# Score terms of the short tiles summed in PSUM by twelve 64-column products instead of by the vector engine

## The chip, the cores and the metric

The kernel runs on one core of a Trainium2 chip. The metric is the device time of one execution in microseconds (us), taken as the median of several runs. PE is TensorE (PEld its weight loads), DVE is VectorE, ACT is ScalarE, POOL is GpSimd, SP is the engine that only starts transfers here.

## What is computed

The reference is one inference step of a two-layer decoder trunk for a prompt of 512 new tokens and 8 sample sequences of 4 tokens. The second layer holds an attention with three branches: compressed keys, selected key blocks, and a window. The change touches only the branch over compressed keys, and of that only the prompt's queries. Cut to it:

```python
s_c = jnp.einsum('btghd,bngd->btghn', qf, k_cmp) * scale          # 31 compressed keys
p_c = masked_softmax(s_c, (cmp_end[None, None, :] <= t)[:, :, None, None, :])
o_c = jnp.einsum('btghn,bngd->btghd', p_c, v_cmp)
...
o = g[..., 0:1] * o_c + g[..., 1:2] * o_s + g[..., 2:3] * o_w
```

To be exact enough, every float32 factor is split into a high and a low part of a reduced format, and a product is made as the sum of three: high times high, high times low, low times high.

## The kernel before

The program is a row of stages. Each is a block in which every engine has its own instruction stream and the streams meet only through semaphores; a stage ends when all engines are through. The prompt attention of the second layer is the stage `c_att`, built by `stage_attend_prompt` (from L1521). It runs from 952.04 us to about 1127 us of the profiled span.

The work is cut into tiles of 128 queries. There are 2 sections (pairs of key heads) and in each 4 query blocks. For one section and one query block the list of tiles, made by `prompt_tiles` (L1773), holds one **short tile** and 16 **row tiles**. A short tile holds the compressed branch of 8 heads: 8 times 32 key columns, 256 scores for each query. A row tile holds one head of one of the other two branches, with 128, 256, 384 or 512 key columns for query block 0, 1, 2 or 3. So there are 8 short tiles and 128 row tiles. They are numbered j in one list; the text calls the short tiles short 1 to short 8.

What each engine does for a tile j:

- PE makes the scores (`pair_scores` L1587 and L1591 for two row tiles at once, `short_scores` L1601 to L1603 for a short one). The last product adds the mask and signals `scored`.
- DVE takes the maximum (`peaks`, L1689) and signals `peaked`. For a short tile it copies the half with the high-low terms out of PSUM (L1683), adds the other half to it (L1684), takes the eight maxima (L1685), and subtracts them (L1686). The three instructions inside are chained by a semaphore on DVE itself (`linked`).
- ACT takes the exponential, straight from PSUM with its sum for a row tile (L1749), in SBUF for a short one (L1744), and signals `exped`.
- DVE makes the reciprocal of the sum (`invert`, L1702; for a short tile four instructions, L1695 to L1699). POOL multiplies by it (L1731, L1733) and signals `normed`.
- PE transposes the probabilities (`turn`, L1611), ACT or DVE moves them out of PSUM (`move`, L1737 and L1668), PE multiplies by the values (L1638).

PE's order is written out in steps of two row tiles. A short tile is appended to the step before it. In step n PE issues: the scores of the step's pair, the scores of a short tile if the step has one, then the transposes of step n-2, then the value products of step n-3. DVE's order goes by single tiles: in turn j it does `peaks(j)`, then `move(j-4)` if that tile is DVE's, then `invert(j-1)`, then, where a group of tiles is finished, a subtraction (L1719). ACT's turn j is the exponential of j, then `move(j-4)` if that tile is ACT's.

Buffers that tie the engines together: scores sit in a ring of 4 PSUM banks, so the scores of tile j wait until tile j-4 is through its exponential, or, if j-4 is a short tile, through `peaked`. The transposes use 2 banks, so the transpose of tile j waits until tile j-2 is moved.

A short tile's bank holds two halves of 256 columns. For each of its 4 query head pairs PE issues one product of 128 columns (high query part times high and low key parts, into both halves, L1601) and one of 64 columns (low query part times high keys, into the first half, L1602). Each product is preceded by the load of its own 128 by 128 weights, which are the query parts.

Of the kernel before, what the change touches and what calls it, by code (L numbers as in the profile page):

```python
# [1520 lines left out]
def stage_attend_prompt(c, name, tiles, leaf, n_groups, late=None, fetch=None, weave=None):  # L1521
# [30 lines left out]
    with ExitStack() as tmp:  # L1552
# [12 lines left out]
        with block as blk:  # L1565
# [5 lines left out]
            @blk.tensor  # L1571
            def _(pe):
                def wait_scores(j):
                    if j >= 4:
                        pe.wait_ge(peaked if j - 4 in shorts else exped, j - 3)
                    if late and j == n_t // 2:
                        pe.wait_ge(late_set, len(late.lo))

                def pair_scores(pair):


                    for j in pair:
                        wait_scores(j)
                    for i, (top_q, top_k) in enumerate(((0, 0), (0, 1), (1, 0))):
                        for j in pair:
                            t, n = tiles[j], max(tiles[j].n, 2 * P)
                            pe.matmul(S(j)[:, 0:n], t.q[top_q], t.keys[top_k][:, 0:n], start=i == 0, stop=False,  # L1587
                                      skip_group_check=True)
                    for j in pair:
                        c0, w, rhs = tiles[j].bias  # L1590
                        pe.matmul(S(j)[:, c0:c0 + w], c.ident_big[:, :], rhs, start=False, stop=True,  # L1591
                                  skip_group_check=True).then_inc(scored, 1)

                def short_scores(j):


                    t = tiles[j]
                    wait_scores(j)
                    by_part = S(j).rearrange("p (part s h n) -> p part s h n", part=2, s=2, n=32)
                    for h, ((q_hi, q_lo), keys) in enumerate(t.heads):  # L1600
                        pe.matmul(by_part[:, :, :, h, :], q_hi, keys, start=h == 0, stop=False, skip_group_check=True)  # L1601
                        pe.matmul(by_part[:, 0, :, h, :], q_lo, keys[:, 0], start=False, stop=False, skip_group_check=True)  # L1602
                    pe.matmul(by_head(S(j)[:, 0:256]), c.ident_big[:, :], t.bias, start=False, stop=True,  # L1603
                              skip_group_check=True).then_inc(scored, 1)

                def turn(j):
                    pe.wait_ge(normed, j + 1)
                    if j >= 2:
                        wait_moved(pe, j - 2)
                    for i in range(tiles[j].n_chunk):  # L1610
                        last = pe.transpose(TB(j)[:, i * P:(i + 1) * P], prob[j % n_prob][:, i * P:(i + 1) * P], c.k("ident"))  # L1611
                    last.then_inc(turned, 1)

                def products(j):

                    t = tiles[j]
                    mine = [(lhsT, probT[j % n_probT][:, k, :]) for k, lhsT in t.values]
                    if t.short:
                        n, chunk, lhsT = t.short
                        mine = [(lhsT, shortT[:, n % 2, chunk, :])] + mine  # L1620
                    return [(OB(t.group)[rows_of(t.side)], lhsT, rhs, t.first and i == 0, t.last and i == len(mine) - 1, i == len(mine) - 1)
                            for i, (lhsT, rhs) in enumerate(mine)]

                def values(step):


                    for j in step:
                        wait_moved(pe, j)
                    pair = [j for j in step if j not in shorts]
                    if not pair:  # L1630
                        return
                    group = tiles[pair[0]].group
                    if group >= 2 and tiles[pair[0]].first:
                        pe.wait_ge(rest, group - 1)
                        pe.wait_ge(top, group - 1)
                    for both in zip(*(products(j) for j in pair)):
                        for out, lhsT, rhs, start, stop, ends in both:
                            last = pe.matmul(out, lhsT, rhs, start=start, stop=stop, skip_group_check=True)  # L1638
                            if ends:
                                last.then_inc(valued, 1)  # L1640

                for n in range(len(steps) + VALUE_S):
                    if n < len(steps):
                        pair = [j for j in steps[n] if j not in shorts]
                        if pair:
                            pair_scores(pair)
                        for j in steps[n]:
                            if j in shorts:
                                short_scores(j)
                    if 0 <= n - TURN_S < len(steps):  # L1650
                        for j in steps[n - TURN_S]:
                            turn(j)
                    if n >= VALUE_S:
                        values(steps[n - VALUE_S])
# [15 lines left out]
            @blk.vector  # L1670
            def _(dve):
                linked = Linked(dve, link)
                more = weave(dve, sem) if weave else iter(())

                def peaks(j):
                    t = tiles[j]
                    dve.wait_ge(scored, j + 1)
                    if j in shorts:
                        n = shorts.index(j)
                        w = prob[j % n_prob][:, 0:256]  # L1680
                        if j >= n_prob:
                            dve.wait_ge(turned, j - n_prob + 1)
                        linked(dve.tensor_copy(w, S(j)[:, 256:512]))  # L1683
                        linked(dve.tensor_tensor(w, S(j)[:, 0:256], w, ALU.add))  # L1684
                        linked(dve.tensor_reduce(peak8[:, n % 2, :], by_head(w), AX_X, ALU.max, negate=True))  # L1685
                        dve.scalar_tensor_tensor(by_head(w), spread(peak8[:, n % 2, :]), BIG / 10, by_head(w),  # L1686
                                                 ALU.min, ALU.add).then_inc(peaked, 1)
                    else:
                        dve.tensor_reduce(peak[:, j % 8:j % 8 + 1], S(j)[:, 0:t.n], AX_X, ALU.max, negate=True).then_inc(peaked, 1)  # L1689

                def invert(j):
                    dve.wait_ge(exped, j + 1)
                    if j in shorts:
                        n = shorts.index(j)
                        linked(dve.reduce_sum(total8[:, n % 2, :], by_head(prob[j % n_prob][:, 0:256]), AX_X))  # L1695

                        linked(dve.tensor_scalar(total8[:, n % 2, :], total8[:, n % 2, :], 0.5, None, ALU.max))
                        linked(dve.reciprocal(inv8[:, n % 2, :], total8[:, n % 2, :]))
                        dve.tensor_tensor(inv8[:, n % 2, :].rearrange("p (s h) -> p s h", s=2),  # L1699
                                          inv8[:, n % 2, :].rearrange("p (s h) -> p s h", s=2), tiles[j].gate, ALU.mult).then_inc(inverted, 1)  # L1700
                    else:
                        dve.reciprocal(inv[:, j % 8:j % 8 + 1], total[:, j % 8:j % 8 + 1]).then_inc(inverted, 1)  # L1702

                done = 0
                for j in range(n_t + VALUE_P + 4):
                    if j < n_t:
                        peaks(j)
                    if 0 <= j - TURN_P < n_t and tiles[j - TURN_P].mover == "dve":
                        move(dve, dve.tensor_copy, j - TURN_P)
                    next(more, None)  # L1710
                    if late and j % 2 and LAG <= j // 2 < LAG + len(late.lo):
                        n = j // 2 - LAG
                        late.fill_lo(dve, stacked, n, n + 1, late_set)
                    if 0 <= j - 1 < n_t:
                        invert(j - 1)
                    while done < n_groups and group_end[done] <= j - VALUE_P - 2:
                        dve.wait_ge(top, done + 1)
                        place = leaf(done)
                        dve.tensor_tensor(place(c.x_lo), OB(done), place(c.x_hi).bitcast(F32), ALU.subtract).then_inc(rest, 1)  # L1719
                        done += 1  # L1720
                for _ in more:
                    pass
# [1031 lines left out]
```

## Time and profile before

| what | value |
|---|---|
| median of 3 runs | 1683.55 us (1682.17 to 1684.34) |
| the profiled execution | 1680.25 us |
| span of its trace, first to last instruction | 1677.4 us |
| PE, share of the span busy | 92% |
| DVE, ACT, POOL | 46%, 36%, 19% |
| mean granted TensorE clock | 0.941 |
| stage `c_att` | 952.04 to about 1127 us |

Times inside the trace are microseconds from the start of the span. "Busy" of PE is modelled, because its products are pipelined: two rows in a row can overlap, and what the engine really takes for a product is read from start to start. The granted clock is given in parts of full speed: 1.00 is 2.4 GHz and 0.50 is 1.2 GHz.

### The profile page before, as it was taken

To read this page: it belongs to the slowest core of one execution; us is meant where nothing else is said; L and a number is where in the kernel's file an instruction comes from. 1 tells how busy PE (TensorE), PEld (TensorE's weight loads), DVE (VectorE), ACT (ScalarE), POOL (GpSimd) and SP (SyncE) were. 2 spreads that over 40 slices of the span, in tenths; PEclk is the share of its full clock that TensorE was granted. 3 is DMA by queue.
4 is the path that set the end of the run, shared out by engine and by line. 5 is a ranking of instruction groups with operands and counts; after the bars stand their busy time and mean duration, and the time that the engine had idled before them with its cause. 6 is when DMAs were issued, how large, how long until landed. Compare 5 with 4: busy or idle time off the path is not lost. (4 is left out here: it accounts for less than half of the span.)

```text
span 1677.4 us, 31656 instructions
## 1 busy us (share of the span) xinstructions
PE 1543.8 (92%) x12527; PEld 1444.9 (86%) x12529; DVE 765.8 (46%) x1496; ACT 608.7 (36%) x1214; POOL 322.4 (19%) x404
## 2 busy tenths in 40 slices
PE   7999397999999999999996799997899999999997
PEld 6999266999999999989995567674889999999996
DVE  4479583533333333343455577764453333333334
ACT  3532372342222222143465566653243222222222
POOL 2700441410000002230204154540250000000220
PEclk9999698899999999989997799997889999999997
DMA  5532002222222233223543140004213332233321
GB/s 159 143 86 71 2 2 76 76 76 87 87 85 88 87 96 87 86 50 79 153 103 86 51 153 2 2 9 120 72 55 88 88 88 88 88 97 87 87 69 53
DMA packets 247113, 132.44 MB, mean 79 GB/s; under 512 B 42100, under 2 KB 244968, under 8 KB 246824
## 3 DMA queue, kind: packets, MB, share of 16 engines
q1 hardware_dynamic: 243272, 124.51, 26.1%
q0 software_dynamic: 3744, 6.64, 1.3%
q8 instruction: 61, 1.00, 0.2%
q14 instruction: 36, 0.29, 0.1%
HBM read 124.81 MB, written 10.43 MB: 81 GB/s over the span
## 5 line engine op out<-in xcount | busy, mean ns | idle before, releaser
L222 PE MATMUL ps<-x_hi,w_hi 128*128 128x272 f32 x2224 | 466.8, 291 | 14.5 <-DVE w_lo L239 7.8
L226 PE MATMUL ps<-x_hi,w_lo 128*128 128x272 f32 x2224 | 463.4, 290 | 0.0
L224 PE MATMUL ps<-x_lo,w_hi 128*128 128x272 f32 x2224 | 461.7, 289 | 0.0
L232 ACT ACTIVATE w_hi<-w_raw 128x1024 fp32r<-128x1024 f32 (+1 forms) x179 | 199.5, 1115 | 569.1 <-PE ps L226 560.0
L239 DVE TENSOR_TENSOR w_lo<-w_raw,w_hi 128x1024 fp32r<-128x1024 f32 (+1 forms) x167 | 223.9, 1341 | 346.9 <-ACT w_hi L232 346.9
L222 PEld LDWEIGHTS ps<-x_hi,w_hi 128*128 128x128 f32 x2224 | 353.1, 190 | 19.7 <-issue 7.2
L224 PEld LDWEIGHTS ps<-x_lo,w_hi 128*128 128x128 f32 x2224 | 352.8, 190 | 0.0
L226 PEld LDWEIGHTS ps<-x_hi,w_lo 128*128 128x128 f32 x2224 | 350.4, 190 | 0.0
L222 PE MATMUL ps<-h_hi,w_hi 128*128 128x272 f32 x704 | 145.9, 288 | 0.0
L226 PE MATMUL ps<-h_hi,w_lo 128*128 128x272 f32 x704 | 145.7, 288 | 0.0
L224 PE MATMUL ps<-h_lo,w_hi 128*128 128x272 f32 x704 | 145.1, 288 | 0.0
L439 POOL TENSOR_TENSOR x_sum<-xT 128x544 f32<-128x544 f32 x4 | 7.1, 1778 | 702.7 <-DVE xT L401 702.7
L222 PEld LDWEIGHTS ps<-h_hi,w_hi 128*128 128x128 f32 x704 | 110.9, 188 | 0.2
L224 PEld LDWEIGHTS ps<-h_lo,w_hi 128*128 128x128 f32 x704 | 110.6, 188 | 0.0
L226 PEld LDWEIGHTS ps<-h_hi,w_lo 128*128 128x128 f32 x704 | 109.9, 189 | 0.0
L1017 DVE TENSOR_TENSOR h_f<-silu,ps 128x544 f32<-128x544 f32 x44 | 31.8, 722 | 154.7 <-PE ps L226 153.3
L1689 DVE TENSOR_REDUCE c_att_peak<-ps 128x1 f32<-128x128 f32 (+3 forms) x128 | 61.0, 481 | 34.5 <-PE ps L1591 34.2
L439 POOL TENSOR_TENSOR x_sum<-x_sum,xT 128x544 f32<-128x544 f32 x20 | 31.0, 1548 | 138.5 <-DVE xT L1056 121.3
L1056 DVE SCALAR_TENSOR_TENSOR xT<-xT,ps 128x544 f32<-128x544 f32 x16 | 11.5, 722 | 89.4 <-PE ps L226 89.4
L766 ACT ACTIVATE c_in_swap<-ps 32x544 f32<-32x544 f32 x56 | 34.5, 616 | 39.9 <-PE ps L226 36.7
L1733 POOL TENSOR_SCALAR c_att_prob<-c_att_prob,c_att_inv,g_rows 128x512 f32<-128x512 f32 (+3 forms) x65 | 40.7, 626 | 36.6 <-DVE c_att_inv L1702 36.1
L1749 ACT ACTIVATE c_att_prob<-ps,c_att_peak 128x512 f32<-128x512 f32 (+3 forms) x65 | 34.8, 535 | 25.1 <-DVE c_att_peak L1689 25.0
(438 smaller groups left out, 2088.4 us busy)
## 6 DMA issues: line engine op xcount, KB each, us to landing
w_raw<-in_ffn_w_gate SPq DMA_DIRECT2D x44, 512.0 KB, 3.7
w_raw<-in_ffn_w_up SPq DMA_DIRECT2D x44, 512.0 KB, 3.7
w_raw<-in_ffn_w_down SPq DMA_DIRECT2D x32, 704.0 KB, 4.2
w_raw<-in_ab_w_in SPq DMA_DIRECT2D x17, 512.0 KB, 4.2
w_raw<-in_c_w_in SPq DMA_DIRECT2D x13, 512.0 KB, 3.9
w_raw<-in_c_w_in SPq DMA_DIRECT2D x16, 256.0 KB, 3.1
w_raw<-in_c_w_out SPq DMA_DIRECT2D x32, 128.0 KB, 2.7
w_raw<-in_ab_w_in SPq DMA_DIRECT2D x10, 256.0 KB, 3.6
```

The lines of the kernel that those rows point to most:

```text
L222: pe.matmul(out, c.w_hi[:, slot, k, :], x_hi[:, k0 + k, cols], start=first, stop=False)
L224: pe.matmul(out, c.w_hi[:, slot, k, :], x_lo[:, k0 + k, cols], start=False, stop=False)
L226: last = pe.matmul(out, c.w_lo[:, slot, k, :], x_hi[:, k0 + k, cols], start=False, stop=end)
L232: return act.activation(c.w_hi[:, slot, 0:kt, :], c.w_raw[:, slot, 0:kt, :], ACT.Copy, scale=scale)
L239: return dve.tensor_tensor(c.w_lo[:, slot, 0:kt, :], c.w_raw[:, slot, 0:kt, :], c.w_hi[:, slot, 0:kt, :].bitcast(F32), ALU.subtract)
L439: eng.tensor_tensor(c.x_sum[:, :], c.xT[:, 0, :] if n == 1 else c.x_sum[:, :], c.xT[:, n, :], ALU.add).then_inc(self.x_summed, 1)
L766: last = act.activation(halves(swap[32 * qd:32 * qd + 32, r % 2, :]), psum_of(n)[o:o + 32], ACT.Copy)
L1017: dve.tensor_tensor(halves(h_f[:, :]), halves(act_g[:, :]), c.ps[:, 2:4, 0:HALF], ALU.mult).then_inc(prod, 1)
L1056: dve.scalar_tensor_tensor(x, x, ALPHA, c.ps[:, bank:bank + 2, 0:HALF], ALU.mult, ALU.add).then_inc(added, 1)
L1689: dve.tensor_reduce(peak[:, j % 8:j % 8 + 1], S(j)[:, 0:t.n], AX_X, ALU.max, negate=True).then_inc(peaked, 1)
L1733: pool.tensor_scalar(w, w, inv[:, j % 8:j % 8 + 1], 1.0 if t.gate is None else t.gate, ALU.mult, ALU.mult).then_inc(normed, 1)
L1749: act.activation(prob[j % n_prob][:, 0:n], S(j)[:, 0:n], ACT.Exp, bias=peak[:, j % 8:j % 8 + 1], accum_out=total[:, j % 8:j % 8 + 1]).then ...
```

## The change

PE no longer makes one 128-column and one 64-column product for each query head pair, but three of 64 columns, all into the first 256 columns of the bank, where they add up. That makes 12 products in place of 8, with the same 768 columns in all, and 12 weight loads in place of 8. DVE no longer copies and no longer adds. It takes the eight maxima from PSUM and subtracts them with PSUM as the other input, writing the result to SBUF. The wait for the probability buffer now stands between the two instructions instead of before the first.

```diff
-                    by_part = S(j).rearrange("p (part s h n) -> p part s h n", part=2, s=2, n=32)
+                    by_side = S(j)[:, 0:256].rearrange("p (s h n) -> p s h n", s=2, n=32)
                     for h, ((q_hi, q_lo), keys) in enumerate(t.heads):
-                        pe.matmul(by_part[:, :, :, h, :], q_hi, keys, start=h == 0, stop=False, skip_group_check=True)
-                        pe.matmul(by_part[:, 0, :, h, :], q_lo, keys[:, 0], start=False, stop=False, skip_group_check=True)
+                        for q, part in ((q_hi, 0), (q_hi, 1), (q_lo, 0)):
+                            pe.matmul(by_side[:, :, h, :], q, keys[:, part], start=h == 0 and q is q_hi and part == 0, stop=False,
+                                      skip_group_check=True)
...
-                        w = prob[j % n_prob][:, 0:256]
+                        x = by_head(S(j)[:, 0:256])
+                        linked(dve.tensor_reduce(peak8[:, n % 2, :], x, AX_X, ALU.max, negate=True))
                         if j >= n_prob:
                             dve.wait_ge(turned, j - n_prob + 1)
-                        linked(dve.tensor_copy(w, S(j)[:, 256:512]))
-                        linked(dve.tensor_tensor(w, S(j)[:, 0:256], w, ALU.add))
-                        linked(dve.tensor_reduce(peak8[:, n % 2, :], by_head(w), AX_X, ALU.max, negate=True))
-                        dve.scalar_tensor_tensor(by_head(w), spread(peak8[:, n % 2, :]), BIG / 10, by_head(w),
+                        dve.scalar_tensor_tensor(by_head(prob[j % n_prob][:, 0:256]), spread(peak8[:, n % 2, :]), BIG / 10, x,
                                                  ALU.min, ALU.add).then_inc(peaked, 1)
```

## Rows read from the trace of the kernel before

**Rows 1.** Who waited for whom, PE, stage c_att: total us, times, longest us.

```profile
PE ps L1611 <- ACT c_att_probT L1737: 6.2, 5, 1.7
PE ps L1611 <- POOL c_att_prob L1733: 3.2, 2, 1.6
...
PE ps L1587 <- DVE c_att_prob L1686: 1.7, 2, 1.1
PE ps L1611 <- POOL c_att_prob L1731: 0.9, 1, 0.9
PE ps L1587 <- DVE shift L1686: 0.6, 1, 0.6
```

**Rows 2.** Busy time by stretch: length, PE, PEld, DVE, ACT, POOL, granted clock, DMA.

```profile
968.18:988.38 20.20, 18.00 (x167) 13.00 (x167) 13.65 (x56) 11.63 (x48) 10.38 (x19) 0.83 0.43 131
...
1054.28:1071.70 17.42, 15.27 (x167) 11.28 (x167) 12.73 (x52) 11.29 (x48) 9.30 (x18) 1.00 0.01 2
```

**Rows 3.** Timeline of PE around short 2: start us, us, instruction, idle before and releaser.

```profile
968.18 0.31 PE L1601 MATMUL ps<-kc,x_hi 128*128 128x128 f32 x1
...
968.40 0.31 PE L1601 MATMUL ps<-kc,x_hi 128*128 128x128 f32 x1
...
969.08 0.29 PE L1603 MATMUL ps<-cmp_bf,ident_big 128*128 128x256 bf16 x1
...
970.65 0.28 PE L1591 MATMUL ps<-causal_bf,ident_big 128*128 128x128 bf16 x2
...
974.80 0.66 PE L1611 MATMUL ps<-tables,shift 128*128 128x128 f32 x2 [1.60 <-POOL c_att_prob L1733]
```

**Rows 4.** Timeline of PE's weight loads, first and last of short 2's eight.

```profile
968.15 0.19 PEld L1601 LDWEIGHTS ps<-kc,x_hi 128*128 128x128 f32 x1
...
968.93 0.19 PEld L1602 LDWEIGHTS ps<-kc,x_lo 128*128 128x128 f32 x1
```

**Rows 5.** Timeline of PE, products of one column with 68-column weights, another stage.

```profile
321.53 1.12 PE L464 MATMUL ps<-tables,sq_sum 128*68 128x1 f32 x16
```

**Rows 6.** Timeline of DVE around short 2, short 3 and short 4.

```profile
971.98 0.40 DVE L1689 TENSOR_REDUCE c_att_peak<-ps 128x1 f32<-128x256 f32 x1
...
990.04 0.42 DVE L1668 COPY c_att_probT<-ps 128x256 f32<-128x256 f32 x1 [0.67 <-PE ps L1611]
...
990.64 0.41 DVE L1683 COPY sq_sum<-ps 128x256 f32<-128x256 f32 x1
...
991.55 0.42 DVE L1685 TENSOR_REDUCE c_att_peak<-sq_sum 128x8 f32<-128x256 f32 x1
...
992.42 0.54 DVE L1689 TENSOR_REDUCE c_att_peak<-ps 128x1 f32<-128x384 f32 x1
992.87 0.41 DVE L1668 COPY tables<-ps 128x256 f32<-128x256 f32 x1
...
997.98 0.56 DVE L1689 TENSOR_REDUCE c_att_peak<-ps 128x1 f32<-128x384 f32 x1 [1.25 <-PE ps L1591]
...
1014.48 0.67 DVE L1689 TENSOR_REDUCE c_att_peak<-ps 128x1 f32<-128x512 f32 x1
```

**Rows 7.** Timeline of PE around short 3, short 4 and short 5.

```profile
989.62 0.38 PE L1611 MATMUL ps<-tables,shift 128*128 128x128 f32 x2
...
991.47 0.28 PE L1591 MATMUL ps<-causal_bf,ident_big 128*128 128x128 bf16 x2
991.59 0.61 PE L1611 MATMUL ps<-tables,c_att_prob 128*128 128x128 f32 x4
...
997.72 0.28 PE L1591 MATMUL ps<-causal_bf,ident_big 128*128 128x128 bf16 x2
...
1013.78 0.28 PE L1591 MATMUL ps<-causal_bf,ident_big 128*128 128x128 bf16 x2
...
1014.23 0.49 PE L1611 MATMUL ps<-tables,c_att_prob 128*128 128x128 f32 x3
...
1044.15 0.41 PE L1611 MATMUL ps<-tables,c_att_prob 128*128 128x128 f32 x2 [0.36 <-ACT c_att_probT L1737]
```

## The prediction, made before the change was run

> **What bounds the kernel now.** I read the view by stretches first, then who waited for whom, then the timelines of PE and DVE around each short tile. In the stage of the change PE is the engine that sets the pace: it works through without idle time except at the short tiles. Its waits there are five groups, 6.2 + 3.2 + 1.7 + 0.9 + 0.6 = 12.6 us [rows 1]. In the timeline they are one wait, or two close together, behind each of the 8 short tiles: 2.0 us at short 1 (1.1 on L1686, 0.9 on L1731), 2.2 at short 2 and 6 (0.6 on L1686, 1.6 at the short tile's transpose), 1.7 at short 3 and 7, 1.2 at short 4 and 8, and 0.36 at short 5 [rows 1, 3, 7]. The releasers carry three engines' names, but they hang on one chain. The transpose of a short tile j waits for the move of tile j-2 by ACT; ACT does that behind the exponential of tile j+2; that waits for DVE's maximum of j+2; and DVE comes to it only after the short tile's four instructions of L1683 to L1686, the maximum of j+1, a move, and the four of `invert`. So the DVE work that the change removes does lie on the path, at 7 places of 8. The profiled run is 2.85 us longer than its span, and nothing of that is touched.
>
> **What is removed.** At short 3 the copy starts at 990.64 and the reduction at 991.55 [rows 6], so copy and add take 0.91 us of DVE's time, with the hand-overs between them; the other seven have the same spacing. The new reduction and subtraction read PSUM where they read SBUF. A reduction of 256 columns from PSUM takes 0.40 us at 971.98 [rows 6] and the one from SBUF 0.42, so I put nothing on that. It is 8 x 0.91 = 7.3 us of DVE work. The new place of the wait for the probability buffer costs nothing: it is for a transpose six tiles back.
>
> **What is added.** PE gets 12 products and weight loads in place of 8. Call x what that costs PE at one short tile. Before, eight products take 969.08 - 968.18 = 0.90 us, a pair of 128 and 64 columns 0.22 [rows 3]. Two readings are possible. If the streamed columns set the pace, x is 0, as there are 768 columns before and after. If the weight loads do, each product costs a load. The loads start from 968.15 to 968.93, seven steps of 0.111 us, evenly [rows 4], although the products alternate between 128 and 64 columns. And where a product streams a single column with 68 columns of weights, 16 of them still take 1.12 us, some 0.06 to 0.07 each [rows 5]: that time can only be the load's, and it grows with the columns of weights (68 to 128 columns: 0.06 to 0.11). Rows 4 and 5 both point to the loads, so I take x = 4 x 0.111 = 0.445 us, with 0 as the other end.
>
> The page "TensorE: Matmul & The Clock Gate" of the Trainium skill, section "LDWEIGHTS (loading the stationary operand)", has a load last its number of columns divided by 1.2, in ns, which is 107 ns for 128 columns; the trace agrees with 111 ns [rows 4], and by the page's figure x would be 0.43 us. Its section "Back-to-back issue gap" has a stream of loads and 128-column products run at about 81 ns each, an estimate of 12 x 0.081 - 0.90 = 0.07 us for x; the 0.111 us of the trace speaks against that here.
>
> **What comes of it, tile by tile.** PE does the x before anything else is late, and DVE's start on the short tile moves with it, as DVE waits just before for a transpose that PE issues behind the short scores (at 990.04, idle 0.67 on L1611) [rows 6]. So DVE ends the short tile 0.91 - x earlier, at all eight. What is late next:
>
> - Next DVE takes the maximum of j+1, and PE must have scored it. DVE sees a score 0.26 us after the start of L1591 (997.72 and 997.98) [rows 6, 7]. At short 2 that is 970.65 + 0.26 = 970.91, before DVE would come at 971.98 - 0.91 = 971.07 [rows 3, 6]. So at short 2, and at 6 and 1 where the tiles are as small, the gain is the full 0.91 - x.
> - At short 3 the score is seen at 991.47 + 0.26 = 991.73, but DVE would come at 992.42 - 0.91 = 991.51: 0.22 lost. Then the move needs a transpose: of the four at 991.59 the last starts at 991.92, and DVE sees one 0.31 after its start (the pair at 989.62, the second at 989.73, the copy at 990.04), 992.23, where DVE would come at 991.73 + 0.45 = 992.18: 0.05 more [rows 6, 7]. The gain is 0.64 - x, at short 3 and 7.
> - At short 4 the score is seen at 1013.78 + 0.26 = 1014.04 against 1014.48 - 0.91 = 1013.57: 0.47 lost. The last of the three transposes at 1014.23 starts at 1014.45 and is seen at 1014.76, where DVE would come at 1014.04 + 0.58 = 1014.62: 0.14 more [rows 6, 7]. The 0.58 is the step of a 512-column reduction, its 0.67 us less the 0.09 by which the next starts early (0.54 and 0.45 at 992.42). The gain is 0.30 - x, at short 4 and 8.
> - At short 5 PE waits only 0.36 us [rows 7], so no more can be had: 0.36 - x.
>
> x shifts both sides of each of these comparisons, so it drops out of them. The sum is 3 x 0.91 + 2 x 0.64 + 2 x 0.30 + 0.36 - 8x = 4.97 - 8x us. With x = 0.445 it is 4.97 - 3.56 = **1.4 us gained**; with x = 0 it is 5.0. Of 7.3 us that DVE loses, 2.3 go to scores and transposes that PE has not made yet, and about 3.6 to the extra loads. All stages after this one start that much earlier; none runs beside it.
>
> **The clock.** Behind short 2 PE idled 0.6 us and then 1.6 us, and when it came back its clock was down: two transposes took 0.66 us at 974.80 [rows 3], against 0.41 for the same two at full clock at 1044.15 [rows 7]. The stretch from short 2 to short 3 has a granted clock of 0.83 and 20.20 us. The same work in the second section, with the same idle times behind short 6, kept 1.00 and took 17.42 [rows 2]. So such a fall costs up to 2.8 us, and it came at one of two alike places. With the change the first of the two waits is gone (PE comes 0.445 later, DVE 0.465 earlier, together more than 0.6), and of the second 1.60 some 1.3 are left (0.465 goes, 0.15 comes back). At short 3 a wait of 1.7 us left the clock at 1.00, so I expect no fall behind short 2 or 6. Against the profiled execution that is 2.8 us. For a median I can't say in how many executions the fall comes; one in two is what I take, 1.4 us.
>
> **The sum.** For the profiled execution 1680.25 - 1.4 - 2.8 = 1676.0 us. The median of the runs shown is 3.3 us above it, so for the median 1683.55 - 1.4 - 1.4 = 1680.8 us.
>
> **The rivals.**
> - *The clock gives nothing in the median.* Either the fall is rare in the runs that are timed, or it comes elsewhere when the phases shift. For it: nothing in a time without a trace shows a fall. Then 1683.55 - 1.4 = 1682.1 us.
> - *Columns set PE's pace.* x is near 0, the gain 4.2 to 5.0 us, with the clock 5.6 to 6.4: about 1677.6 us. Against it the even loads [rows 4].
> - *Slower: products into the same cells wait for each other.* The three products of a head pair now add into the same 64 columns one behind the other. If each had to wait until the one before had landed, its spacing would go from 0.111 towards 0.25 us (a 128-column product lasts 0.31 us [rows 3], and 64 columns fewer take some 0.06 off). The gain is used up at x = 4.97 / 8 = 0.62, a spacing of 0.127 us; at 0.161 us the kernel is 0.2% slower; at 0.25 us x is 2.1 and the time 1683.55 + 8 x 2.1 - 5.0 = 1695 us. Against it: before, the second product of each pair went into cells of the first with no gap to be seen in the 0.22 us of a pair.
> - *The change doesn't do what it says.* DVE's two instructions could be off the path. Rows 1 exclude that for L1686; were it so all the same, only x would be left, 1683.55 + 3.6 = 1687.1 us. I put it with the slower case.
>
> **Chances.** The forecast 0.50, no gain by the clock 0.30, columns 0.15, slower 0.05. A measurement can tell about 0.2% from no change, which is 3.4 us here: below 1680.2 counts as faster, above 1686.9 as slower. Faster takes nearly all of the columns' case and nearly half of the forecast's, since 1680.8 lies so close to the bound: 0.37. Slower is 0.04. The rest, 0.59, is within. The range goes from the columns' case, 1677.6, to 1683.6 (the case without the clock and half the spread of the runs shown, 1.1, with a little for x).
>
> **What would show it.** Twelve products of L1601's place that start 0.11 us apart, 1.33 us up to the mask's product, are the step on x; 0.08 would mean columns. The reductions from PSUM at about 0.42 us and a short tile's DVE part of 0.9 us in place of 1.8. PE's waits behind the short tiles: 1.1 at short 1, 1.3 at 2 and 6, 1.0 at 3 and 7, 0.9 at 4 and 8, none at 5; DVE newly waiting on L1591 for tile j+1 at short 3, 4, 7 and 8. The stretch from short 2 to 3 at a clock of 1.00. The forecast is wrong if the clock falls at other places, or if PE's waits keep their length.

## The result, and the profile after

| | before | after |
|---|---|---|
| median of the timed executions | 1682.62 us (1682.17 to 1684.34, 6) | 1677.09 us (1674.99 to 1680.02, 6) |
| ratio, with its 95% interval | | 0.9966 [0.9953, 0.9978] |
| the profiled execution, its span | 1680.25 us, 1677.4 | 1674.99 us, 1673.3 |
| its mean granted clock | 0.941 | 0.942 |
| the stage of the change, first short tile to the next stage | 175.96 us | 173.45 us |

The change makes the kernel 5.5 us faster, and the interval of the ratio lies clear of 1. I had forecast 1680.8 us, a gain of 2.8, with a range from 1677.6: the gain is twice the forecast, and the time lies below the range. With six executions in place of three the median of the kernel before is 0.9 us lower than the 1683.55 from which the forecast was taken; counted from 1682.62 the forecast would have been 1679.8 us.

The page of the kernel after, busy time of each engine:

```profile
span 1673.3 us, 31704 instructions
...
PE 1544.2 (92%) x12559; PEld 1446.5 (86%) x12561; DVE 759.5 (45%) x1480; ACT 609.4 (36%) x1214; POOL 321.9 (19%) x404
```

DVE has 16 instructions fewer than before (x1496) and 6.3 us less busy time than its 765.8 us, PE has 32 instructions more than its x12527, as the diff says.

Who waited for whom, PE in stage c_att of the kernel after (total us, times, longest us), to be read against [rows 1]:

```profile
PE ps L1612 <- ACT c_att_probT L1736: 4.3, 5, 1.1
...
PE ps L1612 <- POOL c_att_prob L1732: 2.7, 2, 1.3
...
PE ps L1612 <- ACT c_att_prob L1748: 0.7, 1, 0.7
```

The wait on DVE's maximum is gone, and 12.6 us have become 7.7.

Busy time by stretch after (length, PE, PEld, DVE, ACT, POOL, granted clock, DMA), from short 2 to short 3 and from short 6 to short 7, against [rows 2]:

```profile
968.18:985.14 16.96, 15.61 (x171) 11.61 (x171) 12.68 (x54) 11.63 (x48) 10.34 (x19) 1.00 0.37 110
1051.44:1068.38 16.94, 15.59 (x171) 11.63 (x172) 11.87 (x50) 11.29 (x48) 9.27 (x18) 1.00 0.01 1
```

Both stand at a clock of 1.00 now, and the second, which had full clock before too, went from 17.42 to 16.94 us: 0.48 us is what the work alone gave there.

Timeline of PE after, around short 2 (start, us, instruction, idle before and releaser), against [rows 3]:

```profile
968.18 0.39 PE L1602 MATMUL ps<-kc,x_hi 128*128 128x64 f32 x2
968.40 0.28 PE L1602 MATMUL ps<-kc,x_lo 128*128 128x64 f32 x1
...
969.52 0.28 PE L1604 MATMUL ps<-cmp_bf,ident_big 128*128 128x256 bf16 x1
...
974.31 0.41 PE L1612 MATMUL ps<-tables,shift 128*128 128x128 f32 x2 [1.35 <-POOL c_att_prob L1732]
```

Twelve products take 969.52 - 968.18 = 1.34 us, 0.112 each; x is 0.44. Behind short 2 one wait is left, of 1.35 us (1.3 forecast), and the two transposes after it take 0.41 us: full clock.

Timeline of DVE after, short 3, the maximum behind short 4, and short 5, against [rows 6]:

```profile
987.85 0.41 DVE L1682 TENSOR_REDUCE c_att_peak<-ps 128x8 f32<-128x256 f32 x1
988.29 0.42 DVE L1685 SCALAR_TENSOR_TENSOR sq_sum<-c_att_peak,ps 128x256 f32<-128x256 f32 x1
...
1011.05 0.69 DVE L1688 TENSOR_REDUCE c_att_peak<-ps 128x1 f32<-128x512 f32 x1 [0.40 <-PE ps L1591]
...
1038.33 0.69 DVE L1669 COPY c_att_probT<-ps 128x512 f32<-128x512 f32 x1 [0.64 <-PE ps L1612]
```

Two instructions are left of four, 0.41 and 0.42 us long from PSUM. Behind short 4 DVE now waits for the scores of the next tile, as foreseen. Behind short 5 it waits 0.64 us for the transposes of a row tile (512 columns, so four products of PE), which I had not foreseen.

### The profile page after: what moved, and what is told of

It is laid out like the page before. It is cut to its first block and busy times, and to the rows that moved or that the text cites. A ratio compares the mean times of both kernels' runs of the same rounds, so it can differ in the third digit from the quotient of the medians.

```text
span 1673.3 us, 31704 instructions
## 1 busy us (share of the span) xinstructions
PE 1544.2 (92%) x12559; PEld 1446.5 (86%) x12561; DVE 759.5 (45%) x1480; ACT 609.4 (36%) x1214; POOL 321.9 (19%) x404
```

## The experiments

One measure carries most of what follows, so it comes first: the time in us from the first product of one short tile to that of the next, read from PE's timeline of each kernel (the eighth ends with the first product of the next stage). Such a time is called a stretch here. Where the granted clock goes down to half for some microseconds, that is called a fall. The kernels are those of the experiments below.

```
            s1     s2      s3      s4     s5     s6      s7      s8
before      16.14  20.20*  21.71   26.08  18.11  17.42   21.69   34.61
e1 again    17.04  20.05*  21.69   26.09  18.11  17.43   23.17*  34.62
after       16.98  16.96   21.51   26.24  18.55  16.94   21.50   34.77
e4 again    16.99  16.95   21.53   26.26  18.60  16.96   21.50   34.77
e2 PE only  18.75  19.33*  23.67*  26.54  18.55  19.28*  23.63*  35.07
e3 DVE only 15.13  16.52   21.07   25.80  18.11  16.50   21.06   34.33
e5 filled   15.07  17.44   21.69   26.09  18.11  17.42   21.69   34.63
e6 filled   16.97  16.97   21.51   26.26  18.55  16.95   21.49   34.78
e7 start    14.79  16.98   21.52   26.25  18.60  18.42*  21.50   34.77
e8 late inv 16.98  16.83   21.20   25.68  18.59  16.83   21.16   34.21
e9 all      14.86  16.85   21.18   25.68  18.60  16.82   21.15   34.22
*: the granted clock fell to half in it (s1 is partly at half clock in all)
e1 and e5 have the products and the DVE work of before, e4, e6 and e7 those of after
```

Without a fall a stretch of the same work repeats to 0.02 us from kernel to kernel, at short 5 to 0.05. So each part can be read there to a few hundredths, and a fall stands out. A mean clock of 0.83 over 20.20 us [rows 2] is 2 x 0.17 x 20.20 = 6.9 us at half clock, and the stretch is 2.8 us longer than its 17.42; 0.93 over 23.17 us (e1 again, below) is 3.2 us, and 1.5 us longer than 21.69. So each microsecond at half clock costs 0.40 to 0.46 us in these stretches. The first stretch is at half clock for a part that differs from execution to execution.

The theory to be tested: the forecast is about right for the work and too small for the clock, because in the timed executions of the kernel before there are more falls than in its profiled one. Its rival: the work gains more in the median than in the profile.

**The kernel before once more** (no edit).

> The kernel before once more, to see the span and the granted clock of every timed execution, which the first runs of it do not list. Theory W+C (the change saves 1 us of work and waits at full clock, and the rest of the 5.5 us between the medians is half-clock time of TensorE that falls away): ratio 1.000, and the timed executions show a mean granted clock lower than the 0.940 to 0.943 of the changed kernel, by 0.002 to 0.003, which is 7 to 10 us more at half clock. Rival S (the change itself saves 5 us in every execution, by waits that the profiled ones hide): ratio 1.000 and a mean clock of 0.941 to 0.943 at spans that are 5 us longer.

Measured: 1682.67 us (11 executions), ratio 1.0003 [0.9994, 1.0012]. Busy time by stretch, from short 2 to short 3 and from short 7 to short 8:

```profile
970.63:990.68 20.05, 17.86 (x168) 13.01 (x167) 13.55 (x56) 11.63 (x48) 10.33 (x19) 0.83 0.44 132
1074.00:1097.17 23.17, 21.48 (x215) 16.07 (x215) 15.71 (x52) 13.99 (x48) 10.99 (x18) 0.93 0.01 2
```

The clock of the same program fell behind short 2 again, and also behind short 7, where it had not in the first profile. Timeline of PE behind short 7 in this run:

```profile
1081.47 0.41 PE L1611 MATMUL ps<-tables,c_att_prob 128*128 128x128 f32 x2 [1.69 <-ACT c_att_probT L1737]
...
1082.79 1.33 PE L1587 MATMUL ps<-more_stacks,w_lo 64*128 64x384 f32 x6
```

The wait of 1.69 us is the same as the one that I had read as harmless at short 3. Here PE comes back at full clock (0.41 us for two transposes), and the clock drops about a microsecond later: it is 1.00 from 1081.47 to 1082.30 and 0.50 from 1082.40 to 1085.70. Each timed execution also comes with its span and its mean granted clock. Over 24 of the kernel before on this chip, the spans go from 1677.9 to 1683.6 us and the clock is 0.9386 in the mean, which is 2 x (1 - 0.9386) x 1681 = 207 us at half clock. The profiled execution on which the prediction rests has a shorter span than all 24, 1677.4 us at 0.941.

**The products alone.** PE makes the twelve products of after, but the high-low term still goes into the second 256 columns, and DVE copies and adds as before.

```diff
-pe.matmul(by_part[:, :, :, h, :], q_hi, keys, start=h == 0, ...)
-pe.matmul(by_part[:, 0, :, h, :], q_lo, keys[:, 0], start=False, ...)
+for q, part in ((q_hi, 0), (q_hi, 1), (q_lo, 0)):
+    pe.matmul(by_part[:, 0 if q is q_lo else part, :, h, :], q, keys[:, part], ...)
```

> PE's part of the change alone: 12 products of 64 columns in place of 8, still into two halves, and the vector engine copies and adds as before. The result stays the reference's. By the weight loads x = 0.445 us at each of the 8 short tiles, on PE and in front of DVE's work: +3.6 us at full clock, and W+C says nothing of the clock for it except that the waits of PE stay as long as before, so falls stay. The columns' rival: 0. Rival S (no price of the loads in the timed runs): 0 too.

Measured: 1688.54 us (12), ratio 1.0027 [1.0017, 1.0037] or 4.5 us slower (5.6 by the medians), clock 0.9377. The undisturbed stretches grow by 18.55 - 18.11 = 0.44, 26.54 - 26.08 = 0.46 and 35.07 - 34.61 = 0.46 us. Timeline of PE at short 2:

```profile
972.22 0.39 PE L1602 MATMUL ps<-kc,x_hi 128*128 128x64 f32 x2
...
973.45 0.28 PE L1602 MATMUL ps<-kc,x_lo 128*128 128x64 f32 x1
973.57 0.29 PE L1604 MATMUL ps<-cmp_bf,ident_big 128*128 128x256 bf16 x1
```

Again 1.35 us for twelve, though here no product adds into the columns that the one just before it wrote: a wait between products that add into the same place is not what they cost. What is left is the load, one for each product, with 8 x 0.45 = 3.6 us of the 4.5.

**The DVE part alone.** The eight products of before, and DVE reduces and subtracts on the first 256 columns of PSUM. The high-low term, which lies in the second 256, is left out of the result.

```diff
-w = prob[j % n_prob][:, 0:256]
-linked(dve.tensor_copy(w, S(j)[:, 256:512]))
-linked(dve.tensor_tensor(w, S(j)[:, 0:256], w, ALU.add))
-linked(dve.tensor_reduce(peak8[:, n % 2, :], by_head(w), AX_X, ALU.max, negate=True))
+x = by_head(S(j)[:, 0:256])
+linked(dve.tensor_reduce(peak8[:, n % 2, :], x, AX_X, ALU.max, negate=True))
...
-dve.scalar_tensor_tensor(by_head(w), spread(peak8[:, n % 2, :]), BIG / 10, by_head(w),
+dve.scalar_tensor_tensor(by_head(prob[j % n_prob][:, 0:256]), spread(peak8[:, n % 2, :]), BIG / 10, x,
```

> The vector engine's part alone: it neither copies nor adds, and PE makes the 8 products of before into two halves, of which the second is then never read. So the high-low term of the short tiles' scores is left out of the result. By the comparisons of the prediction 0.91 us at short 1, 2 and 6, 0.64 at 3 and 7, 0.30 at 4 and 8: 4.6 us, and nothing at short 5 (the move waits for a transpose there, as the trace of the changed kernel shows); with the clock that the shorter waits keep, 6 to 9 us. If DVE's whole work lay on the path, 7.3 us before any clock.

Measured: 1673.54 us (5), ratio 0.9944 [0.9931, 0.9957], clock 0.9414. At full clock the stretches shorten by 17.42 - 16.50 = 0.92 (short 6), 0.63 (short 7), 0.28 (short 4 and 8) and 0.00 (short 5). Stretches 2 to 8 together gain 157.04 - 153.39 = 3.65 us (with 17.42 for the 20.20 of before). With 0.91 for the first that is 4.6 us of the 9.4 measured, and the rest goes with the higher clock. Who waited for whom, PE, same stage:

```profile
PE ps L1611 <- ACT c_att_probT L1735: 4.3, 5, 1.1
...
PE ps L1611 <- POOL c_att_prob L1731: 2.7, 2, 1.4
...
PE ps L1611 <- POOL c_att_prob L1729: 0.7, 1, 0.7
```

The waits are those of the kernel after, 7.7 us again: x doesn't fill them, it moves both sides, as the prediction had it.

**The change once more** (no edit of the kernel after), on the chip of the three above.

> The changed kernel once more beside the three others on one chip. If the 5.5 us are real, ratio 0.9966 again within 0.001; if they came of the chip or the hour, the ratio goes to 0.998 to 0.999, the 1.1 us of work and 1 to 2 us of clock. Work by the sum of its parts: e2 plus e3, +3.6 - 4.6 = -1.0 us at full clock.

Measured: 1677.51 us (6), ratio 0.9969 [0.9958, 0.9981], clock 0.9417. The parts add up: by the ratios, 4.5 us more for the products alone and 9.4 less for DVE alone make 4.9 less, and the whole gives 5.2 less (by the medians 5.6 more, 9.4 less, and 5.4 less for the whole). The trace of the products alone has a fall in four stretches (marked above), that of the whole change and that of DVE alone in none of the stretches 2 to 8. These are single executions; they suggest that the clock comes back with the shorter waits, so with DVE's part, and the next experiment tests it.

**The waits filled, in the kernel before.** Nothing of the change is made. Ahead of the late transpose PE runs ten small products whose result nobody reads, into a PSUM region that is overwritten later, at short 2, 3, 4, 6, 7 and 8, as soon as the exponential allows it.

```diff
 for j in steps[n - TURN_S]:
+    if j in shorts and shorts.index(j) not in (0, 4):
+        pe.wait_ge(exped, j + 2)
+        for i in range(10):
+            pe.matmul(c.ps[:, (j + 1) % 4, 0:6 * TS], c.ident_big[:, :], c.new_bf[:, :], start=True, stop=True)
     turn(j)
```

> The kernel before, with 10 extra products of 192 bf16 columns (about 0.09 us each, 0.9 us in all) put in front of the short tile's transpose at every short tile but the first and the fifth. They write a score bank that is free at that point and is overwritten afterwards, so the result stays the reference's, and they fall into waits of 1.2 to 1.7 us of TensorE. If the falls of the clock behind the short tiles are caused by TensorE's waiting, they go: the mean granted clock rises from 0.9386 to about 0.941, and the time falls by 3 to 4.5 us, 1678.5 to 1680, though the vector engine's work is untouched. If the 5.5 us of the change are the vector engine's instructions themselves and the clock goes along with them by chance, the time stays at 1682.9 or rises by up to 1 us.

Measured: 1677.91 us (6) against 1683.04 before on its chip, ratio 0.9964 [0.9951, 0.9976], clock 0.9427 against 0.9375. Timeline of PE behind short 2, and the stretch of short 2 by the view of stretches:

```profile
972.36 1.00 PE L1655 MATMUL ps<-new_bf,ident_big 128*128 128x192 bf16 x10
974.05 0.41 PE L1611 MATMUL ps<-tables,shift 128*128 128x128 f32 x2 [0.69 <-POOL c_att_prob L1737]
```

```profile
967.44:984.88 17.44, 16.16 (x177) 11.99 (x177) 13.50 (x55) 11.64 (x48) 10.19 (x19) 1.00 0.40 113
```

This run carries the argument. The useful work is not faster: stretches 2 to 4 and 6 to 8 are those of before at full clock, to 0.02 us. Yet the kernel gains about as much as with the whole change. That gain can only be the clock's, and it comes from the waits behind short tiles, since nothing else was touched. Which falls went in the timed executions isn't seen, and the profile alone would not prove it: its first stretch is shorter as well (15.07 us), where nothing was filled.

**The waits filled, in the kernel after**, with six products each, else the same edit.

> The changed kernel with 6 such products at the same six places, some 0.5 us inside waits of 0.9 to 1.3 us. By the clock theory there is nothing left to save behind the short tiles, since the changed kernel shows no fall there: 1677.3 us again within 1, mean clock 0.942. If filled waits save time for another reason than falls, it gains the same 3 to 4.5 us here too.

Measured: 1678.18 us (6), ratio 0.9972 [0.9960, 0.9984], clock 0.9412. The change's own ratio is 0.9969 (measured on another chip): with its waits at 1.35 us and less there is nothing left to fill that a median shows, and so the change and the filling had gained the same thing.

**PE kept running ahead of the stage**, in the kernel after, with four more products in an idle time of 3.1 us at the start of the stage, of which 1.2 us stay.

```diff
 second(pe, 1)
+keep_running(c, pe, 0, 4)
```

> The changed kernel with four float32 products of 272 columns (about 0.45 us each) at the end of the stage before c_att, where TensorE otherwise stands idle for 3.1 us and then works at half clock for 3.4 to 10 us. By the clock theory keeping it busy for 1.8 of the 3.1 us avoids the fall, or a part of it: 2 to 4 us less than the changed kernel, 1673.5 to 1675.5 us, and a clock of 0.943 to 0.945. If the start's half clock comes from what lies before (the stage before has waits of its own), no gain, or a loss of up to 1 us.

Measured: 1677.40 us (5), ratio 0.9967 [0.9955, 0.9980]. A miss: the first stretch did shrink, from 16.98 to 14.79 us in the profile, but the median is that of the change. The clock rose as expected, to 0.9432 from the 0.9412 of the kernel above on the same chip. That is 7 us less at half clock, and 0.8 us of time. In this profile there is a fall behind short 6 (18.42), which costs 1.5 us, so the changed kernel isn't free of them either. It came 0.4 us or so after a wait of 1.35 us. Timeline of PE there:

```profile
1056.95 0.41 PE L1612 MATMUL ps<-tables,c_att_prob 128*128 128x128 f32 x2 [1.35 <-POOL c_att_prob L1732]
```

Where the rest went stays open.

**The short tile's reciprocal later.** In the kernel after, DVE does `invert` of a short tile (all but the first) one step later, out of the way of the maximum that the exponential waits for.

```diff
-if 0 <= j - 1 < n_t:
+if 0 <= j - 1 < n_t and not (j - 1 in shorts and j - 1):
+    if j - 2 in shorts and j - 2:
+        invert(j - 2)
     invert(j - 1)
```

> The changed kernel, in which the vector engine takes the maximum of the second tile behind a short one before the short tile's four reciprocal instructions, not after (all short tiles but the first). By the chain of the prediction (transpose of the short tile behind the move of j-2 by ACT, behind the exponential of j+2, behind its maximum) the maximum comes 0.97 us earlier, and POOL's multiplication of the short tile becomes the last one: at short 7 it would end at 1075.2 in place of a transpose at 1075.66, so 0.35 us there, about 0.5 at short 4 and 8, nothing at short 5: 2 to 2.5 us less than the changed kernel, 1675 us. If that chain were not the one that holds TensorE, the time stays at 1677.4 or rises.

Measured: 1676.69 us (7) against 1683.50, ratio 0.9962 [0.9949, 0.9976]. Who waited for whom, PE, same stage:

```profile
PE ps L1612 <- POOL c_att_prob L1732: 2.6, 3, 1.2
...
PE ps L1612 <- POOL shift L1732: 1.5, 2, 1.2
PE ps L1612 <- POOL sq_sum L1732: 0.7, 1, 0.7
PE ps L1612 <- POOL x_sum L1732: 0.3, 1, 0.3
PE ps L1612 <- ACT c_att_probT L1738: 0.3, 1, 0.3
```

The releaser is POOL now nearly everywhere, ACT only for 0.3 us: the chain over DVE's maximum is no longer the last one, and the next bound is POOL's part of the probabilities. The trace gains 0.11 to 0.56 us a stretch (nothing at short 5), 2.0 us in stretches 2 to 8. In the ratio that can't be told from the change's own.

**All three together**: the later `invert`, four filling products, PE kept running.

> The same, with 4 filling products at the six short tiles and the 4 float32 products at the end of the stage before. By the clock theory there is next to nothing to gain from the filling, since no falls are left behind the short tiles, and the start gave 0 to 0.5 us: 1674 to 1675.5 us. If falls are left in some executions, 1 us less and a narrower spread.

Measured: 1673.87 us (6), ratio 0.9944 [0.9929, 0.9959], clock 0.9442, 187 us at half clock. It beats both kernels: by the ratio 9.4 us below the one before, and some 4 us below the change (0.9966 and 0.9969, measured on other chips). The later `invert` alone, on the same chip, is 2.8 us slower. The parts alone came to 0.9972, 0.9967 and 0.9962. Its mean clock is the highest of all kernels here, and its profile has the short first stretch of the started kernel (14.86 us) and no fall behind short 6 (16.82). Why the start gains something here and nothing by itself is not shown.

## Why the prediction was right and wrong

**Right: the path and the price of the loads.** The DVE work was on the path: PE's waits behind the short tiles were 12.6 us before and are 7.7 after, 7.5 by the list of the forecast. The products cost what their weight loads cost, x = 0.44 against 0.445. The page "TensorE: Matmul & The Clock Gate" of the Trainium skill, section "LDWEIGHTS (loading the stationary operand)", gives 107 ns for a load of 128 columns, and the trace agrees with 112 ns from product to product. Its section "Back-to-back issue gap" gives about 81 ns for a load and a product of 128 columns in a stream; the f32 products here take 112 ns, and the measurement decides. The comparisons with the scores and transposes of the next tile held: 0.91, 0.64 and 0.30 us forecast, 0.92, 0.63 and 0.28 measured with the DVE part alone. The rival of products that wait for each other in the same columns is out, and so is the one that DVE's work is off the path.

**Wrong at short 5.** I took the 0.36 us that PE waits as gained. The wait stayed, 0.35 us:

```profile
1041.31 0.41 PE L1612 MATMUL ps<-tables,c_att_prob 128*128 128x128 f32 x2 [0.35 <-ACT c_att_probT L1736]
```

The comparison with the next transposes, which I made for short 3 and 4, I left out here: DVE's copy waits 0.64 us for four of them, PE's own work. So short 5 costs its x in full (18.55 against 18.11), and at full clock the stretches 2 to 8 (with 17.42 for 20.20) gain 157.04 - 156.47 = 0.57 us, where my terms give 0.95 for these seven. The first stretch, for which I had forecast 0.47 less, ran at half clock for another part in each execution and decides nothing.

**Wrong in size: the clock in the median.** This is the step that put the forecast above the measurement. I took "one in two" falls of 2.8 us, 1.4 us. The timed executions of the kernel before have 207 us at half clock in the mean (24 of them), those of the kernel after 196 (6, clock 0.9415): 11 us, at 0.40 to 0.46 us for each 4.4 to 5.1 us. With 0.6 us of work (1.0 if the first stretch gave its 0.47) that is 5.0 to 6.1 us, and 5.5 were measured. By itself this sum proves little, and that it comes so close is partly luck. The price was read in two stretches and doesn't hold everywhere: the filled kernel before had 18 us less at half clock than the one before on its chip, which would be 7 to 8 us, and gained 5.1; the kernel with PE kept running had 7 us less than the filled one after, and gained 0.8. That the waits behind the short tiles cause it is shown by the filled kernel before, 0.9964 with no work removed, and by the filled kernel after, which gains nothing more. Three readings led there:

- The 3.3 us between the profiled execution and the median I carried over as a plain offset. For the most part they were falls of the clock, the very thing that the change takes away: 0.9386 against 0.941 is 8 us more at half clock. The profiled execution was among the fastest of its kind.
- "At short 3 a wait of 1.7 us left the clock at 1.00" was one place in one execution. Behind short 7 the same wait was followed by a fall when the kernel ran again, and with the products alone falls came behind short 2, 3, 6 and 7. So not only short 2 and 6 but also 3 and 7 were at stake.
- The rival with the larger gain was there (1677.6 us), but for a wrong reason, streamed columns as the pace. I had none in which the clock gives more than one fall in every second execution.

**Nearly right by accident.** For the profiled execution I forecast 1676.0 us, and it took 1674.99. The stage gave 2.5 us and not 4.2: short 1 stood at half clock for longer (1.3 us with its forecast gain) and short 5 missed 0.36. Of the 4.1 us between the two spans, 1.6 lie outside the stage, where both kernels have the same code: 0.8 ahead of it (it starts at 952.04 and at 951.20) and 0.8 behind. Falls come and go there too. The view of stretches well before the stage, first the kernel before:

```profile
740.00:780.00 40.00, 35.06 (x221) 33.65 (x221) 19.00 (x26) 21.16 (x30) 11.38 (x9) 0.80 0.23 63
```

and the kernel after:

```profile
740.00:780.00 40.00, 35.16 (x234) 33.80 (x234) 19.97 (x27) 21.57 (x31) 11.39 (x9) 0.85 0.21 57
```

0.85 against 0.80 over 40 us is 4 us less at half clock, and by the starts of its instructions the kernel after came out of it 1.4 us further ahead. It gave that back just before the stage, where the same 32 products of PE take 3.66 us in the kernel before and 5.32, at half clock for a part, in the kernel after:

```profile
945.31 3.66 PE L2196 MATMUL ps<-cp_w,sq_sum 128*15 128x128 f32 x32
...
942.81 5.32 PE L2195 MATMUL ps<-cp_w,sq_sum 128*15 128x128 f32 x32
```

The change has nothing to do with either. A difference of two single executions can be right for such reasons.

## What to carry to other kernels

Look at the mean clock of every timed execution before one profile is taken for the kernel: where the profiled one is faster than the median, the difference may be falls of the clock behind waits, and a change that shortens those waits gains it. Where PE has waits of one to two microseconds at many places, a few products in them whose result nobody reads tell in a few timed executions how much of a gain is clock and how much is work, and they may be all that is needed: here they gave 0.9964 where the rewrite gave 0.9966. For narrow f32 products count weight loads, not columns: splitting 8 products into 12 with the same columns cost PE 0.45 us at each short tile, and so at full clock seven of them gained 0.6 us together for 7 x 0.91 us of DVE work removed.

## What was not expected of the hardware

- The same program with the same waits kept its clock behind short 7 in one execution (21.69 us) and lost it in another (23.17). With PE kept running ahead of the stage a fall came behind a wait of 1.35 us (18.42 us for 16.94). Such a wait is a risk, not a fixed cost, and its mean can't be seen in one trace.
- After such a wait the engine came back at full clock, worked for about a microsecond, and only then the clock dropped (1081.47 to 1082.30 at 1.00, above). The instruction that ran right behind the wait need not show the fall; the granted clock of the stretch does.
- Filling 1.9 of the 3.1 us of idle time ahead of the stage gave 2.2 us in the first stretch of the trace, a higher mean clock (0.9432) and nothing in the median. It is not settled why.
